# Weight loads issued from ScalarE's DMA queue instead of SyncE's, in an eight-core encoder layer

## What was changed

The `W` steps that load from the rounded copies leave SyncE's function and stand in ScalarE's, at the same places of the list. Waits, source, slot and semaphore of each load are as before. Nothing else moves.

```diff
         def act(e):
             e.wait_ge(s_const, 48)
             e.activation(out=A32(o_sink, [[1, 4]]), in_=A32(o_sink, [[1, 4]]), func=AF.Exp).then_inc(a_es, 1)
+            cast_seen = False
             for it in order:
                 k = it["k"]
                 if k == "Q":
@@
+                elif k == "W" and not it["cast"]:
+                    s = it["slot"]
+                    if it["gw"]:
+                        e.wait_ge(p_g, it["gw"])
+                    if it["wb_w"]:
+                        e.wait_ge(s_wb[s], it["wb_w"])
+                    if not at_start(it["src"]) and not cast_seen:
+                        e.wait_ge(s_cast, 16 * 42)
+                        cast_seen = True
+                    n = w_dims(it["src"])
+                    e.dma_start(out=A16(o_w[s], [[1, n]]), in_=DR(wb_d[it["src"][0]], it["src"][1] * P * n, [[n, P], [1, n]])).then_inc(s_w[s], 16)
                 elif k == "NS":
@@ def sp(e):
-            cast_seen = False
             for it in order:
                 k = it["k"]
-                if k == "W" and not it["cast"]:
-                    s = it["slot"]
-                    if it["gw"]:
-                        e.wait_ge(p_g, it["gw"])
-                    if it["wb_w"]:
-                        e.wait_ge(s_wb[s], it["wb_w"])
-                    if not at_start(it["src"]) and not cast_seen:
-                        e.wait_ge(s_cast, 16 * 42)
-                        cast_seen = True
-                    n = w_dims(it["src"])
-                    e.dma_start(out=A16(o_w[s], [[1, n]]), in_=DR(wb_d[it["src"][0]], it["src"][1] * P * n, [[n, P], [1, n]])).then_inc(s_w[s], 16)
-                elif k == "WB":
+                if k == "WB":
```

## The program it belongs to

```python
for l in range(DEPTH):
    x = x + 0.5 * swiglu(rms_norm(x, norm_ffn1[l]), w_gate1[l], w_up1[l], w_down1[l])      # D_FF = 2816
    x = x + mixer(rms_norm(x, norm_mix[l]), w_in[l], a_sink[l], w_out[l], cos, sin)
    x = x + 0.5 * swiglu(rms_norm(x, norm_ffn2[l]), w_gate2[l], w_up2[l], w_down2[l])
return rms_norm(x, norm_final)

def swiglu(h, w_gate, w_up, w_down):
    return (silu(h @ w_gate) * (h @ w_up)) @ w_down
# mixer: one projection h @ w_in; group A windowed attention (+-128 tokens, sink logit, rotary),
# group B dilated windows (128,1), (512,4), (2048,16) merged by their softmax denominators;
# then concat(A, B) @ w_out
```

## Where the time went without the edit

| | |
|---|---|
| time, median of 3 runs | 3077.2 us (3071.97 to 3079.86) |
| profiled execution, its own time | 3071.25 us |
| its span, slowest core (core 0) | 3069.4 us |
| spans of the eight cores | 3040.3 to 3069.4 us |
| granted TensorE clock, cores | 0.975 to 0.981 |
| PE busy | 2792.0 us (91%) |
| DVE busy | 1782.2 us (58%) |
| ACT busy | 893.6 us (29%) |
| POOL busy | 479.2 us (16%) |
| DMA queue q1 (hardware) | 366.34 MB, 36.3% of 16 engines' span |
| DMA queue q0 (software, GpSimd's) | 130.83 MB, 19.5% |

### Its profile

How to read it: one execution, slowest core, us unless ns; L and a number is a source line. 1 busy time by engine, 2 the same in 40 slices (tenths; PEclk the granted TensorE clock), 3 DMA queues, 4 the chain that set the end, 5 groups by cost and what they waited for, 6 DMA issues and landing times.

```text
span 3069.4 us, 47192 instructions; the slowest of 8 cores (3040.3 to 3069.4 us)
## 1 busy us (share of the span) xinstructions
PE 2792.0 (91%) x16002; PEld 1275.5 (42%) x16308; DVE 1782.2 (58%) x1963; ACT 893.6 (29%) x902; POOL 479.2 (16%) x624
## 2 busy tenths in 40 slices
PE   5988988989899999999889999799999998999996
PEld 2433433434344444444344444344444443444443
DVE  4654533644456655556577677654675768644534
ACT  2220302321132312544223242355432334122111
POOL 0000013000310014322341110223211011000000
PEclk9999999989999999999999999899999999999998
DMA  9887576464455446666564545367476543643522
GB/s 221 194 208 164 177 174 175 123 152 154 117 149 178 128 140 181 180 192 185 161 201 145 179 128 168 117 201 236 135 222 196 157 144 114 213 156 116 175 78 83
DMA packets 195322, 500.20 MB, mean 163 GB/s; under 512 B 34100, under 2 KB 60468, under 8 KB 193524
## 3 DMA queue, kind: packets, MB, share of 16 engines
q1 hardware_dynamic: 143972, 366.34, 36.3%
q0 software_dynamic: 51120, 130.83, 19.5%
HBM read 415.78 MB, written 143.07 MB: 182 GB/s over the span
## 4 chain that ended last, share of the span: by engine, by line
PE 68%; DMA 11%; DVE 7%; issue 6%; ACT 4%; SPq 2%; POOL 1%; DVEq 0%; ACTq 0%; POOLq 0%; another core or an unknown queue 0%
PE ps L905 37%; PE ps L916 20%; PE ps L940 4%; PE ps L976 3%; PE ps L1011 2%; DMA big<-x 2%; DMA kns<-big 2%; DMA big<-c_gu 2%; DVE big L1159 1%; ACT big L1067 1%; DMA kbs<-big 1%; DMA big<-cats 1%; DVE big L1124 1%; DMA vs<-big 1%; POOL big L1338 1%
## 5 line engine op out<-in xcount | busy, mean ns | idle before, releaser
L905 PE MATMUL ps<-big 128*128 128x512 bf16 x7052 | 1603.4, 383 | 110.8 <-ACT big L1083 30.4
L905 PEld LDWEIGHTS ps<-big 128*128 128x128 bf16 x7240 | 697.1, 99 | 963.1 <-issue 166.6
L916 PE MATMUL ps<-big 128*128 128x512 bf16 x3086 | 693.6, 381 | 15.5 <-DVE big L1145 8.5
L1124 DVE SCALAR_TENSOR_TENSOR big<-big,ps 128x1024 f32<-128x1024 f32 x198 | 241.3, 1218 | 471.4 <-ACT big L1067 470.8
L916 PEld LDWEIGHTS ps<-big 128*128 128x128 bf16 x3168 | 304.6, 98 | 383.1 <-issue 27.2
L1096 ACT ACTIVATE big<-ps 128x1024 bf16<-128x1024 f32 x288 | 296.5, 1030 | 523.4 <-PE ps L976 523.0
L1067 ACT ACTIVATE big<-ps 128x1024 f32<-128x1024 f32 x198 | 202.8, 1024 | 683.5 <-PE ps L905 676.7
L1145 DVE SCALAR_TENSOR_TENSOR big<-ps,big 128x1024 f32<-128x1024 f32 x144 | 176.1, 1223 | 296.3 <-PE ps L916 289.7
L1263 DVE TENSOR_TENSOR big<-big 128x1024 bf16<-128x1024 bf16 x288 | 210.6, 732 | 203.2 <-ACT big L1096 203.0
L1138 DVE TENSOR_TENSOR big<-big,ps 128x1024 bf16<-128x1024 f32 x198 | 240.8, 1216 | 77.7 <-PE ps L905 74.6
L1282 DVE RECIPROCAL big<-big 128x128 f32<-128x128 f32 x256 | 234.0, 935 | 6.6
(11 more groups left out here) (75 smaller groups left out, 1531.8 us busy)
## 6 DMA issues: line engine op xcount, KB each, us to landing
big<-c_gu SPq DMA_DIRECT2D x176, 512.0 KB, 4.2
big<-c_d SPq DMA_DIRECT2D x128, 352.0 KB, 3.7
big<-x SPq DMA_DIRECT2D x40, 512.0 KB, 5.0
big<-x SPq DMA_DIRECT2D x8, 2048.0 KB, 15.6
x1s<-big SPq DMA_DIRECT2D x32, 512.0 KB, 7.1
big<-vs POOLq DMA_DIRECT2D x32, 512.0 KB, 7.9
big<-c_wout SPq DMA_DIRECT2D x32, 512.0 KB, 8.1
big<-x1s SPq DMA_DIRECT2D x8, 2048.0 KB, 11.2
```

The costliest lines, as they stand in the source:

```text
L905: ins = e.matmul(out=PS(b + t, [[1, TT]]), lhsT=A16(wo + dc * 256, [[1, P]]), rhs=A16(oh + (dc * SUP + t * TT) * 2, [[1, TT]]), start=(dc ...
L916: ins = e.matmul(out=PS(b + t, [[1, TT]]), lhsT=A16(o_w[it["slot"]] + q * 256, [[1, P]]), rhs=A16(o_act + (q * SUP + t * TT) * 2, [[1, TT] ...
L1124: e.scalar_tensor_tensor(out=fl(o_th), in0=fl(o_th), scalar=1.0, in1=PS(b, [[1, SUP]]), op0=ALU.add, op1=ALU.mult).then_inc(v_r, 1)
```

## Expected

TensorE, busy 91% of the span, was taken to bound the kernel; -16, -3 and +3 sum to -16 us at best, -12 with waits on weights only three quarters gone: 3065 us, range 3047 to 3085.

## Timing with the edit

The kernel needs nearly the same time, 0.44% more.

The change made the kernel slower: 3095.0 us in the median against 3077.3 us, a ratio of 1.0044 (95% interval 1.0025 to 1.0063), or some 13 us. (The two medians are over all executions; every ratio leaves out those in which one half of the chip ran at a lowered clock, and a ratio called undisturbed, one of mean times, leaves out as well those of the kernel before in which a core's clock was 0.961 or lower, three of nine in the first set of experiments and three of 23 in the second, where every other one has 0.970 or more.) The profiled execution has a span of 3085.9 us on its slowest core, core 7, with 3054.1 to 3085.9 us over the eight.

What follows compares the result with a forecast made beforehand.

Steps and rivals of the forecast that it cites:

- The waits on gate-and-up blocks go when the loads have a queue of their own (-12 to -16 us): TensorE's two waits for gate-and-up blocks, 16.3 us together, go almost wholly, as loads no longer stand behind x1 stores: -12 to -16 us.
- ScalarE's V copies come sooner (-3 us): ScalarE's V and KN copies wait in part for stores on SyncE's queue, which weights no longer precede: -3 us.
- ScalarE pays about 3 us: Some 360 issues of 0.32 us on ScalarE, mostly covered, delay its exponentials and copies that TensorE awaits: +3, at most 6 us.
- The other side, ScalarE late or exposed, 3094 us: ScalarE issues loads late or on the path; a quarter of 115 us exposed gives +17 us, 3094 us; slower given 0.15.

## Afterwards

### Why the prediction was wrong

It forecast 3065 us and faster; the kernel took 3095.0 us, 1.0044 of before, outside the range as well. What each of its steps came to:

**The waits on gate-and-up blocks go when the loads have a queue of their own (-12 to -16 us).** This step failed. They fell from 14.4 to 10.0 us (mean of the cores), while the waits on down blocks rose from 0.5 to 3.8: on weights of all kinds TensorE waited 13.8 us instead of 14.9, and 15.5 in a second execution of the changed kernel. The slow load near 623 us took 25.75 us instead of 28.55. And the fall on gate-and-up blocks was not the new queue's doing: with the loads on ScalarE's queue but SyncE held by its old waits, the waits on these blocks came to 13.7 us. So a queue of its own did not take the load out of the stores' way. At this place the mean busy share of the core's 16 DMA engines was 0.94 before and 1.04 after (the profile's count can come out a little above 1), with the stores of x1 and GpSimd's rounding of the late weights. The Trainium skill ("DMA: Bandwidth & Descriptors", section "Issuing engines are not separate DMA queues") says that DMAs of the scalar, sync and gpsimd engines run on the same 16 DMA engines and interleave; the trace agrees, with 4.2 us to landing before and after for the median gate-and-up block.

**ScalarE's V copies come sooner (-3 us).** Right in sign and too small: TensorE's wait for them fell from 28.3 to 20.8 us. The reason given, that weights no longer precede the stores on the queue, brought at most 2 of these 7.5 us. With the weights gone from the queue and SyncE still passing through their waits the figure was 26.2. What helps is that SyncE is no longer held by a weight's slot when a store is ready.

**ScalarE pays about 3 us.** Too much, if anything. ScalarE with all 360 waits and a copy of 349 ns behind each made the kernel 1.0001 of before (0.9977 to 1.0024). That fits the reason which the prediction gave: waits that end with a matmul ahead of ScalarE's next work block nothing, and 115 us of issues fit into an engine that is idle 71% of the time.

**The other side, ScalarE late or exposed, 3094 us.** The time came out there by chance: the reason, some 29 us of issues exposed, is ruled out by the kernel with ScalarE's waits and copies, which was no slower than 1.0024 of before.

**What the sum left out: the order that one queue had kept.** The sum had no term for weight loads that take from other transfers, nor for SyncE issuing earlier. This decides the outcome. In the one queue of before, a bulk load of TensorE's next input was followed by weight loads with time to spare, which queued behind it. And a bulk load that was not yet urgent stood behind weight loads that waited for a slot, and so was held back. The change took both away:

- Sharing. `cats` (1 MB), which TensorE needs at once, now lands in 19.1 us instead of 14.7, since the `w_out` blocks issued right behind it move at the same time on the other ring (they land in 6.1 instead of 8.1 us, which nobody needs). It costs 8 us of lag at two places. Putting back only the three weight loads behind each load of `cats`, 24 of 360, took the lag there from +7.5 to -2.2 us and the kernel from 1.0045 to 1.0006 of before, which is 0.996 (0.993 to 0.998) of the changed kernel. This is the main cause of the measured loss: without it the change comes out about even. The Trainium skill ("DMA: Bandwidth & Descriptors", section "Queues, rings and completion order") says that each DMA engine takes turns between the queue rows that have work, packet by packet; these landings agree.
- Run-ahead. At two places SyncE issued the loads of x1 for the next half stretch early, the 2 MB ones by 34 to 42 us by the work. They fell on GpSimd's load of `d2s` (the denominators that VectorE's merge needs), 29.66 us against 16.9 on core 7, and TensorE waited 16.3 us for the merges (mean of the cores, 7.5 before). It costs 12 to 13 us of lag at two places. Making SyncE pass through the weights' old waits took this to 1.5 us. But the same freedom brought 13 us elsewhere, at five places (with the waits 3.0 were left). That kernel still lost 10.4 us where `cats` is waited for and stood at 1.0032 of before (0.9988 to 1.0076), or 1.005 (1.002 to 1.008) against those executions of before in which every core's clock was 0.970 or more: no better than the change. Run-ahead thus moved much and netted little.

With both repaired (SyncE's waits kept, three loads behind each bulk load of x, x1 and `cats` on its queue) the kernel was at 0.9957 of before (0.9926 to 0.9988). Against those executions of before in which every core's clock was 0.970 or more it was 0.998 (0.996 to 1.000). So the loss is gone with both repaired; that anything was won over the kernel before is not shown.

A wait can cost more than its length: around one of 7.5 us the granted clock was 0.91 over 40 us instead of 1.00, and the matmuls there were busy some 2.7 us longer. Over the kernel TensorE's waits rose by 10.6 us in the mean of the cores and the lag by 18.3 in that trace (the one trace of before lies some 8 us to the fast side; against the trace of the kernel with ScalarE's copies it is 5.7 us of waits and 10.6 of lag).

Still open: the loss of about 8 us between 500 and 700 us. The kernel with ScalarE's copies, no slower than the one before, has 3.1 of it, so some 5 are the change's, and neither SyncE's waits (+8.0) nor the loads behind `cats` (+9.7) touched it. TensorE's waits in this stretch rose from 14.4 to 19.7 us (mean of the cores), and 3.8 us of that are a wait on down blocks that hardly stood there before; what those loads met was not tested.

### What to carry to other kernels

The one DMA queue here kept an order and, through the waits of the engine that issues from it, a pace. Before splitting a queue, list which bulk transfer is needed at once and what stands behind it, and what each wait holds back that would otherwise start: a transfer with time to spare belongs behind the urgent one on the same queue. A wait on a load that is bound by busy DMA engines, as near 623 us here, was not cured by another queue: it took 25.75 us instead of 28.55.

### What the runs showed of the hardware beyond expectation

360 stores of 512 B to HBM per core, each of 128 pieces of 4 bytes, 0.21 MB in all, made a kernel of 3.08 ms take 4.96 ms (1.607 of before, from three executions). In the profiled one, of 5.06 ms, the pieces took 1.1% of the DMA engines' time by themselves, but the 143,972 packets of the queue that was not changed took 60.4% of a span of 5053.5 us instead of 36.3% of 3069.4: 2.7 times as long each. The Trainium skill ("DMA: Bandwidth & Descriptors", section "Specifications") says that below 512 B per transfer the DMA engine does a read-modify-write; no run here tells whether that is the cause.

A weight load's issue, 0.32 us in the median, took up to 9.2 us on SyncE's queue, for a `w_out` block (core 0; 9.2 to 11.1 over the cores). On ScalarE's queue it took at most 0.72 us (core 0; 0.74 over the cores).
